# Two-layer hybrid encoder on one core: x's last split placed behind a bank sum, one weight placed ahead of the token sums

## The chip, the cores and the metric

The kernel runs on one core of one Trainium2 chip. The metric is the device time of one execution in microseconds (us), lower is better. Three executions of the kernel before are known, and one more that the hardware profiler took.

## The reference, cut to what matters

```python
# x is (1, 256, 2048) float32, D_FF = 5632, two layers
for layer in range(2):
    h = rms_norm(x, mix_norm_g[layer])
    x = x + (conv_attention_mixer(h, ...) if layer == 0 else short_conv_mixer(h, ...))
    h = rms_norm(x, ffn_norm_g[layer])
    x = x + (silu(h @ w_gate[layer]) * (h @ w_up[layer])) @ w_down[layer]
```

Layer 0 mixes with a causal convolution (31 taps) beside banded attention, layer 1 with a short gated convolution, `y = W_out(B * conv_w3(C * h))`. Everything is float32, and nearly all of the time is dense products of 256 tokens with weights read once from HBM.

## The kernel before, in words

**Two parts of every number.** TensorE multiplies in a reduced form of float32, so each operand is cut into a high part (a rounded copy) and a low part (the rest). A product is three matmuls: high by high, high by low, low by high. ScalarE makes the high part of every weight (`highs`, L1150, the copy at L1168), VectorE or GpSimd the low part (`lows`, L1590, at L1597; GpSimd's `low`, L614, at L618).

**Slots.** The weights go through in slots, numbered over the whole program: 128 x 1024 elements (two K tiles of 512 columns), or 128 x 1536 for a slot of a combined product. There is a ring of four places for high and low parts (`RING = 4`): the high part of slot s waits until TensorE has used slot s - 4 (`w_used`, in `high`), and SyncE loads a slot into a raw place when the low part of the load four before it is made (`place_free`, L483). Up to the first FFN unit and in the down projections, odd slots have their low part made on GpSimd and even ones on VectorE (`Plan.job`); in a unit all are VectorE's (`Plan.unit`).

**Units.** The gate and the up projection of one block of 512 columns (and the two column groups of the short convolution's input projection) are a unit of 17 slots, o to o + 16. Part of the K tiles is multiplied by a fast 2x2 scheme with seven block products in place of eight: slots o, o + 1, o + 3, o + 5, o + 6, o + 9 and o + 12 are such products (`product`, L724: 3 K tiles x 3 matmuls = 9 matmuls), with sums of weights (`remake`, L1991, the subtraction at L1994, four in a unit) and sums of x's parts. The other ten are plain (`rest`, L736: 2 K tiles x 2 token blocks x 3 = 12 matmuls). Products that share a PSUM bank are taken out and added by VectorE (`bank_sum`, L1998). The first of these sums, `u2_ready`, has read bank `pairs[2][0]` after product o + 6, and TensorE's product o + 9 writes that bank again, so it waits for `u2_ready`.

**Entries.** A unit that comes right behind a residual sum is an entry with a norm: unit (0, 0), unit ("sc", 0) and unit (1, 0), three in the program. There the last of four blocks of x is only just added up. TensorE transposes it between slots o + 2 and o + 3, VectorE multiplies it by the gains (L1611) and takes its low parts (L1616) in `x_split` (L1604), with ScalarE's high parts in between (`x_highs`, L1204, at L1179). TensorE wants x's last block ahead of slot o + 11. ScalarE then takes the squares of that block for the norm (`x_squares`, L1222).

**The end of the down projection.** `down` of layer 0's last chunk gives two blocks of x to the next entry while its third job (first slot d[2] = 343) runs. `sums_second` (L1641) splits the second block and makes the token sums for the 2x2 scheme, with ScalarE's `sums_highs_second` (L1198). Job d[2] has slots 343 to 350, and slot 351 is the first of the fourth job, d[3].

Every engine has its instructions in an order written out by hand, and waits on semaphores only. An engine that waits holds everything written behind it. The parts that matter here:

```python
product(o + 6, a, ...)                      # TensorE, L1022 on
rest(o + 7, ...); rest(o + 8, ...)
pe.wait_ge(u2_ready, n + 1)
product(o + 9, a, ...)
rest(o + 10, ...)
if norm is not None:
    x_split(norm, 3)                        # waits for x's last low part
rest(o + 11, ...)
```

Of the kernel before, what the change touches and what calls it, by code (L numbers as in the profile page):

```python
# [117 lines left out]
def encoder_kernel(nc, x_in, w_in, w_out, sc_in, sc_out, w_gate, w_up, w_down, cols_in, tables_in, out):  # L118
# [6 lines left out]
    NJ = D // NB  # L125
# [138 lines left out]
    with ExitStack() as ctx:  # L264
# [876 lines left out]
        def _(act):  # L1141
# [8 lines left out]
            def highs(s_from, s_to):  # L1150

                for o in range(s_from, min(s_to, SLOTS)):
                    if o in LOAD:
                        act.wait_ge(w_loaded[LOAD[o] % RING], 16 * (LOAD[o] // RING + 1))
                    else:
                        n, i = UNIT_BASE.index(UNIT_OF[o]), o - UNIT_OF[o]
                        if i in MADE:
                            act.wait_ge(t_made, 4 * n + MADE[i])
                        else:
                            act.wait_ge(s_loaded[PRODUCT_PLACES[i]], 16 * (n + 1))  # L1160
                    high(o)
# [319 lines left out]
            def unit(layer, i, at, before=None, norm=None, gate_before=None):  # L1481

                n, o, _ = UNIT[(layer, i)]
                highs(at, o + 3)
                if gate_before is not None:
                    bg_out(gate_before)
                highs(o + 3, o + 4)
                if before is not None:
                    silus(layer, before)
                snapshot(n, o)  # L1490
                highs(o + 4, o + 7)
                highs(o + 7, o + 8)
                if before is not None:
                    y_highs(layer, before)
                highs(o + 8, o + 9)
                if gate_before is not None:
                    z_highs(gate_before)
                if norm is not None:
                    x_highs(norm, NJ - 1)
                highs(o + 9, o + 12)  # L1500
                if norm is not None:
                    x_squares(NJ - 1)
                highs(o + 12, o + 16)
                if norm is not None:
                    norm_root(norm)
                highs(o + 16, o + 17)
                if norm is not None:
                    act.wait_ge(rstd_ready, norm + 1)
                return o + 17

            def down(layer, ch, at, norm_after=None):

                u0, u1 = CHUNKS[ch]
                n = chunk_slots(ch)
                d = [JOB[("down", layer, ch, nb)][0] for nb in range(NJ)]
                highs(at, d[0] + 4)
                silus(layer, u1 - 1)
                highs(d[0] + 4, d[1] + 4)
                y_highs(layer, u1 - 1)
                if norm_after is None:  # L1520
                    end = d[3] + n
                    highs(d[1] + 4, end)
                    return end
                highs(d[1] + 4, d[2] + 5)
                sums_highs_first(norm_after)
                x_squares(0)
                highs(d[2] + 5, d[2] + 8)
                sums_highs_second(norm_after)
                x_squares(1)
                highs(d[2] + 8, d[3] + 7)  # L1530
                x_highs(norm_after, 2)
                x_squares(2)
                return d[3] + 7
# [47 lines left out]
        def _(dve):  # L1581
# [56 lines left out]
                if norm == 2:  # L1638
                    sum_low(("a21", norm), xA_hi[:, :, :], xA_lo[:, :, :], raw0[:, 1, 0:SK, :])

            def sums_second(norm):  # L1641
                done = 4 * (norm - 1)
                for t in range(TT):
                    n, bank, _ = GROUP[("x", norm, 1, t)]
                    dve.wait_ge(t_ready, n + 1)
                    dve.wait_ge(lo_ready, LOW[("s3", norm)] + 1)
                    nc.vector.tensor_tensor(scaled[:, t, :, :], bank4(bank), gain(norm, 1),
                                            ALU.mult).then_inc(t_read[bank], 1)
                for t in range(TT):
                    _, bank, uses = GROUP[("x", norm, 1, t)]  # L1650
                    dve.wait_ge(t_read[bank], uses + 1)
                nc.vector.tensor_tensor(raw0[:, 1, 0:SK, :], raw0[:, 1, 0:SK, :], scaled[:, 1, 0:SK, :],
                                        ALU.add).then_inc(x_sum_ready, 1)
                dve.wait_ge(x_sum_ready, done + 2)
                nc.vector.tensor_tensor(raw0[:, 0, 0:SK, :], raw0[:, 1, 0:SK, :], raw0[:, 0, 0:SK, :],
                                        ALU.subtract).then_inc(x_sum_ready, 1)
                dve.wait_ge(x_sum_ready, done + 3)
                nc.vector.tensor_tensor(sums[:, 1, 0:SK, :], scaled[:, 0, 0:SK, :], raw0[:, 0, 0:SK, :],
                                        ALU.subtract).then_inc(x_sum_ready, 1)
                for t in range(TT):  # L1660
                    sum_low(("x", norm, 1, t), xT_hi[:, BK:2 * BK, tok(t)], xT_lo[:, BK:2 * BK, tok(t)],
                            scaled[:, t, :, :])
                sum_low(("s1", norm), xT_hi[:, 0:SK, tok(1)], xT_lo[:, 0:SK, tok(1)], raw0[:, 1, 0:SK, :])
                sum_low(("s2", norm), xS_hi[:, 0, :, :], xS_lo[:, 0, :, :], raw0[:, 0, 0:SK, :])
                dve.wait_ge(x_sum_ready, done + 4)
                sum_low(("s4", norm), xS_hi[:, 2, :, :], xS_lo[:, 2, :, :], sums[:, 1, 0:SK, :])
# [359 lines left out]
            def unit(layer, i, at, before=None, after=None, norm=None, gate_before=None):  # L2026

                n, o, uses = UNIT[(layer, i)]
                lows(at, o + 2)
                dve.wait_ge(s_loaded[2], 16 * (n + 1))  # L2030
                remake(n, 1, 0, 2, 0)
                lows(o + 2, o + 3)
                if before is not None:
                    gate_sums(layer, before)
                if after is not None:
                    after()
                lows(o + 3, o + 4)
                if before is not None:
                    multiply(layer, before)
                else:  # L2040
                    lows(o + 4, o + 5)
                dve.wait_ge(t_made, 4 * n + 1)
                remake(n, 2, 0, 1, 0)
                if before is not None:
                    lows(o + 4, o + 5)
                lows(o + 5, o + 7)
                dve.wait_ge(t_made, 4 * n + 2)
                remake(n, 3, 2, 1, 2)
                lows(o + 7, o + 8)
                if before is not None:  # L2050
                    y_lows(layer, before)
                if gate_before is not None:
                    gate_products(gate_before)
                lows(o + 8, o + 9)
                if gate_before is not None:
                    gate_lows(gate_before)
                if norm is not None:
                    x_split(norm, NJ - 1)
                lows(o + 9, o + 10)
                remake(n, 4, 3, 3, 0)  # L2060
                dve.wait_ge(w_used, o + 7)
                if n:
                    dve.wait_ge(gated_ready, n)
                bank_sum(snap[:, 1, :], pairs[2][0], snap[:, 0, :]).then_inc(u2_ready, 1)
                lows(o + 10, o + 11)
                dve.wait_ge(u2_ready, n + 1)
                if n:
                    dve.wait_ge(mixed_ready, n)
                bank_sum(snap[:, 2, :], pairs[2][1], snap[:, 1, :]).then_inc(w_sum_ready, 1)
                lows(o + 11, o + 13)  # L2070
                dve.wait_ge(w_used, o + 10)
                dve.wait_ge(w_sum_ready, n + 1)
                bank_sum(snap[:, 1, :], pairs[2][0], snap[:, 1, :]).then_inc(u3_ready, 1)
                lows(o + 13, o + 14)
                dve.wait_ge(u3_ready, n + 1)
                bank_sum(snap[:, 3, :], pairs[2][1], snap[:, 1, :]).then_inc(pair_read[2], 1)
                lows(o + 14, o + 16)
                if norm is not None:
                    norm_stats(norm)
                lows(o + 16, o + 17)  # L2080
                up_sums(layer, i)
                return o + 17
# [9 lines left out]
            def down(layer, ch, at, norm_after=None):  # L2092
# [20 lines left out]
                lows(d[2] + 3, d[2] + 5)  # L2113
                sums_first(norm_after)
                lows(d[2] + 5, d[2] + 8)
                sums_second(norm_after)
                lows(d[2] + 8, d[3] + 3)
                add_down(layer, ch, 2, d[3])
                lows(d[3] + 3, d[3] + 7)
                x_split(norm_after, 2)  # L2120
# [174 lines left out]
```

## Time and profile before

| what | value |
|---|---|
| three executions | 2094.84, 2096.84, 2097.55 us (median 2096.84) |
| the profiled execution | 2092.85 us |
| its span, first to last instruction | 2091.0 us |
| outside the span | 1.85 us |
| TensorE busy | 2061.4 us, 99% |
| VectorE busy | 1462.6 us, 70% |
| ScalarE busy | 1113.9 us, 53% |
| GpSimd busy | 470.7 us, 23% |
| granted TensorE clock, mean | 0.998 |

In the profile PE is TensorE, PEld its weight load, DVE VectorE, ACT ScalarE, POOL GpSimd, SP SyncE. A row of the timeline has the start in us from the span's start, the busy time in us, engine, line, operation and tiles, a count where equal ones in succession are merged, and in brackets the idle time ahead of it and what ended that. Matmuls overlap: each is shown with 0.39 us though the next starts about 0.23 us later, so lost time on PE is read from the distance of starts.

### The profile page before, as it was taken

To read this page: it belongs to the slowest core of one execution; us is meant where nothing else is said; L and a number is where in the kernel's file an instruction comes from. 1 tells how busy PE (TensorE), PEld (TensorE's weight loads), DVE (VectorE), ACT (ScalarE), POOL (GpSimd) and SP (SyncE) were. 2 spreads that over 40 slices of the span, in tenths; PEclk is the share of its full clock that TensorE was granted. 3 is DMA by queue.
4 is the path that set the end of the run, shared out by engine and by line. 5 is a ranking of instruction groups with operands and counts; after the bars stand their busy time and mean duration, and the time that the engine had idled before them with its cause. 6 is when DMAs were issued, how large, how long until landed. Compare 5 with 4: busy or idle time off the path is not lost.

```text
span 2091.0 us, 24352 instructions
## 1 busy us (share of the span) xinstructions
PE 2061.4 (99%) x9598; PEld 1717.4 (82%) x9598; DVE 1462.6 (70%) x1468; ACT 1113.9 (53%) x1265; POOL 470.7 (23%) x260
## 2 busy tenths in 40 slices
PE   9999899999999999999999999999999999999999
PEld 8888777888888888888888888888888888888887
DVE  5786879955887358873776884578738984389832
ACT  6677566544555445554554554455545554455542
POOL 3776630022000420014211014400140003300033
PEclk9999999999999999999999999999999999999999
DMA  7543455556565565645666555566465555655554
GB/s 250 164 130 110 143 202 171 181 181 212 185 229 170 187 214 194 237 150 175 210 207 199 160 192 189 178 214 234 151 225 197 174 191 191 240 181 181 191 191 162
DMA packets 208450, 394.30 MB, mean 189 GB/s; under 512 B 11344, under 2 KB 21968, under 8 KB 208336
## 3 DMA queue, kind: packets, MB, share of 16 engines
q1 hardware_dynamic: 207760, 392.21, 56.5%
q8 instruction: 76, 1.25, 0.2%
q10 hardware_dynamic: 576, 0.53, 0.1%
q14 instruction: 38, 0.31, 0.0%
HBM read 390.60 MB, written 2.10 MB: 188 GB/s over the span
## 4 chain that ended last, share of the span: by engine, by line
PE 89%; DVE 4%; issue 4%; ACT 2%; POOL 1%; DVEq 0%; ACTq 0%; POOLq 0%
PE pair L664 11%; PE pair L666 11%; PE pair L665 11%; PE pair L747 11%; PE pair L745 11%; PE pair L746 11%; PE pair L730 6%; PE pair L732 6%; PE pair L731 6%; PE tbank L760 2%; DVE w_lo L1597 1%; DVE pair L1752 1%; ACT w_hi L1168 1%; POOL cv L630 1%; DVE s_raw L1994 0%
## 5 line engine op out<-in xcount | busy, mean ns | idle before, releaser
L1168 ACT ACTIVATE w_hi<-w_raw 128x1024 fp32r<-128x1024 f32 x584 | 616.7, 1059 | 612.0 <-PE pair L666 306.6
L1597 DVE TENSOR_TENSOR w_lo<-w_raw,w_hi 128x1024 fp32r<-128x1024 f32 x425 | 539.0, 1270 | 403.1 <-ACT w_hi L1168 402.3
L618 POOL TENSOR_TENSOR w_lo<-w_raw,w_hi 128x1024 fp32r<-128x1024 f32 x159 | 388.1, 2442 | 1605.1 <-ACT w_hi L1168 1605.0
L745 PE MATMUL pair<-w_hi,xT_hi 128*128 128x512 f32 x1040 | 404.7, 389 | 0.4 <-DVE w_lo L1597 0.4
L747 PE MATMUL pair<-w_hi,xT_lo 128*128 128x512 f32 x1040 | 404.7, 389 | 0.0
L746 PE MATMUL pair<-w_lo,xT_hi 128*128 128x512 f32 x1040 | 404.6, 389 | 0.0
L1168 ACT ACTIVATE w_hi<-s_raw 128x1536 fp32r<-128x1536 f32 x182 | 270.9, 1489 | 182.0 <-PE pair L747 125.3
L1597 DVE TENSOR_TENSOR w_lo<-s_raw,w_hi 128x1536 fp32r<-128x1536 f32 x182 | 318.5, 1761 | 62.9 <-ACT w_hi L1168 62.8
L664 PE MATMUL pair<-w_hi,yT_hi 128*128 128x512 f32 x704 | 274.9, 390 | 1.0 <-POOL w_lo L618 1.0
L666 PE MATMUL pair<-w_hi,yT_lo 128*128 128x512 f32 x704 | 274.1, 389 | 0.0
L665 PE MATMUL pair<-w_lo,yT_hi 128*128 128x512 f32 x704 | 273.9, 389 | 0.0
L745 PEld LDWEIGHTS pair<-w_hi,xT_hi 128*128 128x128 f32 x1040 | 195.2, 188 | 41.3 <-DVE w_lo L1597 0.8
L746 PEld LDWEIGHTS pair<-w_lo,xT_hi 128*128 128x128 f32 x1040 | 195.2, 188 | 40.6
L747 PEld LDWEIGHTS pair<-w_hi,xT_lo 128*128 128x128 f32 x1040 | 195.2, 188 | 40.5
L1994 DVE TENSOR_TENSOR s_raw<-s_raw 128x1536 f32<-128x1536 f32 x104 | 182.3, 1752 | 0.0
L664 PEld LDWEIGHTS pair<-w_hi,yT_hi 128*128 128x128 f32 x704 | 132.2, 188 | 28.4 <-issue 1.4
L666 PEld LDWEIGHTS pair<-w_hi,yT_lo 128*128 128x128 f32 x704 | 132.1, 188 | 27.6
L665 PEld LDWEIGHTS pair<-w_lo,yT_hi 128*128 128x128 f32 x704 | 132.2, 188 | 27.2
L1998 DVE TENSOR_TENSOR snap<-pair,snap 128x512 f32<-128x512 f32 x156 | 134.9, 865 | 24.6 <-PE pair L747 24.6
L730 PE MATMUL pair<-w_hi,xT_hi 128*128 128x512 f32 x312 | 123.6, 396 | 0.0
L732 PE MATMUL pair<-w_hi,xT_lo 128*128 128x512 f32 x312 | 121.8, 390 | 0.0
L731 PE MATMUL pair<-w_lo,xT_hi 128*128 128x512 f32 x312 | 121.3, 389 | 0.0
(198 smaller groups left out, 2561.6 us busy)
## 6 DMA issues: line engine op xcount, KB each, us to landing
w_raw<-in_w_down SPq DMA_DIRECT2D x176, 512.0 KB, 4.1
w_raw<-in_w_up SPq DMA_DIRECT2D x110, 512.0 KB, 6.5
w_raw<-in_w_gate SPq DMA_DIRECT2D x110, 512.0 KB, 3.8
w_raw<-in_sc_in SPq DMA_DIRECT2D x72, 512.0 KB, 4.4
s_raw<-in_w_gate SPq DMA_DIRECT2D x44, 768.0 KB, 8.1
s_raw<-in_w_up SPq DMA_DIRECT2D x44, 768.0 KB, 8.4
w_raw<-in_w_in SPq DMA_DIRECT2D x52, 512.0 KB, 4.1
w_raw<-in_w_out SPq DMA_DIRECT2D x32, 512.0 KB, 3.6
```

The costliest lines, as they stand in the source:

```text
L618: nc.gpsimd.tensor_tensor(w_lo[at], raw(o), w_hi[at].bitcast(F32), ALU.subtract).then_inc(w_lo_pool, 1)
L664: nc.tensor.matmul(o, hi(k, t), w_hi[:, r, kk, :], start=first, stop=False)
L665: nc.tensor.matmul(o, hi(k, t), w_lo[:, r, kk, :], start=False, stop=False)
L666: mm = nc.tensor.matmul(o, lo(k, t), w_hi[:, r, kk, :], start=False, stop=end)
L730: nc.tensor.matmul(bank, hi[:, k, :], w_hi[:, r, k, :], start=(start and k == 0), stop=False)
L731: nc.tensor.matmul(bank, hi[:, k, :], w_lo[:, r, k, :], start=False, stop=False)
L732: mm = nc.tensor.matmul(bank, lo[:, k, :], w_hi[:, r, k, :], start=False, stop=(stop and k == SK - 1))
L745: nc.tensor.matmul(b, x_hi(k, t), w_hi[:, r, kk, :], start=(first[t] and kk == 0), stop=False)
L746: nc.tensor.matmul(b, x_hi(k, t), w_lo[:, r, kk, :], start=False, stop=False)
L747: mm = nc.tensor.matmul(b, x_lo(k, t), w_hi[:, r, kk, :], start=False, stop=end)
L1168: nc.scalar.activation(w_hi[:, o % RING, tiles_of(o), :], raw(o), ACT.Copy).then_inc(w_hi_ready, 1)
L1597: nc.vector.tensor_tensor(w_lo[at], raw(o), w_hi[at].bitcast(F32), ALU.subtract).then_inc(w_lo_dve, 1)
```

## The change

At entries with a norm, ScalarE makes the high parts of o + 9 and o + 10 ahead of x's high parts instead of behind them. VectorE no longer splits x between the low parts of o + 8 and o + 9: low part o + 9, the bank sum with `u2_ready` and low part o + 10 come first, then x's split, then the fourth `remake`, which stood ahead of the bank sum. At units without a norm nothing changes. In layer 0's last down projection ScalarE makes one weight more (slot 351) ahead of the high parts of the second block and the token sums, and VectorE's order has that slot's low part ahead of the sums' low parts.

```diff
 # ScalarE, unit
-                highs(o + 8, o + 9)
+                highs(o + 8, o + 9 if norm is None else o + 11)
                 if gate_before is not None:
                     z_highs(gate_before)
                 if norm is not None:
                     x_highs(norm, NJ - 1)
-                highs(o + 9, o + 12)
+                highs(o + 9 if norm is None else o + 11, o + 12)
 # ScalarE, down
-                highs(d[2] + 5, d[2] + 8)
+                highs(d[2] + 5, d[2] + 9)
                 sums_highs_second(norm_after)
                 x_squares(1)
-                highs(d[2] + 8, d[3] + 7)
+                highs(d[2] + 9, d[3] + 7)
 # VectorE, sums_second
-            def sums_second(norm):
+            def sums_second(norm, between=None):
...
+                if between is not None:
+                    between()
                 for t in range(TT):
                     sum_low(("x", norm, 1, t), xT_hi[:, BK:2 * BK, tok(t)], xT_lo[:, BK:2 * BK, tok(t)],
                             scaled[:, t, :, :])
 # VectorE, unit
-                if norm is not None:
-                    x_split(norm, NJ - 1)
                 lows(o + 9, o + 10)
-                remake(n, 4, 3, 3, 0)
+                if norm is None:
+                    remake(n, 4, 3, 3, 0)
                 dve.wait_ge(w_used, o + 7)
                 if n:
                     dve.wait_ge(gated_ready, n)
                 bank_sum(snap[:, 1, :], pairs[2][0], snap[:, 0, :]).then_inc(u2_ready, 1)
                 lows(o + 10, o + 11)
+                if norm is not None:
+                    x_split(norm, NJ - 1)
+                    remake(n, 4, 3, 3, 0)
 # VectorE, down
-                sums_second(norm_after)
-                lows(d[2] + 8, d[3] + 3)
+                sums_second(norm_after, lambda: lows(d[2] + 8, d[2] + 9))
+                lows(d[2] + 9, d[3] + 3)
```

## Rows read from the trace of the kernel before

**Rows 1.** The page: TensorE's busy time, and the main DMA queue (packets, MB, share)

```profile
PE 2061.4 (99%) x9598; PEld 1717.4 (82%) x9598; DVE 1462.6 (70%) x1468; ACT 1113.9 (53%) x1265; POOL 470.7 (23%) x260
...
q1 hardware_dynamic: 207760, 392.21, 56.5%
```

**Rows 2.** Waits of PE: who waited for whom, us in total, times, longest

```profile
PE pair L730 <- DVE snap L1998: 2.5, 3, 2.0
```

**Rows 3.** Timeline of PE, first entry, end of slot o + 8 to o + 10

```profile
336.01 0.39 PE L747 MATMUL pair<-w_hi,xT_lo 128*128 128x512 f32 x1
338.38 0.50 PE L730 MATMUL pair<-w_hi,xS_hi 128*128 128x512 f32 x1 [1.99 <-DVE snap L1998]
...
340.56 0.39 PE L745 MATMUL pair<-w_hi,xT_hi 128*128 128x512 f32 x1
```

**Rows 4.** Timeline of PE, second and third entry, around slot o + 9

```profile
1041.80 0.39 PE L730 MATMUL pair<-w_hi,xS_hi 128*128 128x512 f32 x1
...
1049.05 0.39 PE L747 MATMUL pair<-w_hi,xT_lo 128*128 128x512 f32 x1
1049.70 0.50 PE L730 MATMUL pair<-w_hi,xS_hi 128*128 128x512 f32 x1 [0.26 <-DVE snap L1998]
...
1051.90 0.40 PE L745 MATMUL pair<-w_hi,xT_hi 128*128 128x512 f32 x1
...
1401.41 0.50 PE L730 MATMUL pair<-w_hi,xS_hi 128*128 128x512 f32 x1 [0.26 <-DVE snap L1998]
```

**Rows 5.** Timeline of DVE, first entry, lows of o + 7 to the bank sum

```profile
328.66 2.36 DVE L1597 TENSOR_TENSOR w_lo<-w_raw,w_hi 128x1024 fp32r<-128x1024 f32 x2
330.93 1.29 DVE L1611 TENSOR_TENSOR scaled<-tbank,cols 128x512 f32<-128x512 f32 x2
...
334.30 1.76 DVE L1597 TENSOR_TENSOR w_lo<-s_raw,w_hi 128x1536 fp32r<-128x1536 f32 x1 [0.68 <-ACT w_hi L1168]
335.97 1.75 DVE L1994 TENSOR_TENSOR s_raw<-s_raw 128x1536 f32<-128x1536 f32 x1
337.64 0.68 DVE L1998 TENSOR_TENSOR snap<-pair,snap 128x512 f32<-128x512 f32 x1
```

**Rows 6.** Timeline of ACT, first entry: x's highs, squares, the high of o + 12

```profile
331.66 1.23 ACT L1179 ACTIVATE xT_hi<-scaled 128x512 fp32r<-128x512 f32 x2 [3.62 <-DVE scaled L1611]
...
336.06 0.61 ACT L1225 ACTIVATE junk<-xs 128x512 f32<-128x512 f32 x1
...
338.09 1.47 ACT L1168 ACTIVATE w_hi<-s_raw 128x1536 fp32r<-128x1536 f32 x1
```

**Rows 7.** Timeline of DVE, second entry: the low of slot o + 8

```profile
1041.11 1.23 DVE L1597 TENSOR_TENSOR w_lo<-w_raw,w_hi 128x1024 fp32r<-128x1024 f32 x1 [0.68 <-ACT w_hi L1168]
```

**Rows 8.** Timeline of PE, layer 0's last down projection, slot 350 to 351

```profile
1003.14 0.39 PE L666 MATMUL pair<-w_hi,yT_lo 128*128 128x512 f32 x1
1004.50 0.47 PE L664 MATMUL pair<-w_hi,yT_hi 128*128 128x512 f32 x1 [0.97 <-POOL w_lo L618]
```

**Rows 9.** Timeline of ACT, the same stretch: highs 348 to 350, sums, highs from 351

```profile
990.16 2.96 ACT L1168 ACTIVATE w_hi<-w_raw 128x1024 fp32r<-128x1024 f32 x3
996.46 1.23 ACT L1179 ACTIVATE xT_hi<-scaled 128x512 fp32r<-128x512 f32 x2 [3.33 <-DVE scaled L1647]
...
1000.83 3.90 ACT L1168 ACTIVATE w_hi<-w_raw 128x1024 fp32r<-128x1024 f32 x4
```

**Rows 10.** Timeline of POOL, the same stretch: lows of 349, then of 351 and 353

```profile
992.25 2.49 POOL L618 TENSOR_TENSOR w_lo<-w_raw,w_hi 128x1024 fp32r<-128x1024 f32 x1 [6.01 <-ACT w_hi L1168]
1001.97 5.73 POOL L618 TENSOR_TENSOR w_lo<-w_raw,w_hi 128x1024 fp32r<-128x1024 f32 x2 [7.23 <-ACT w_hi L1168]
```

**Rows 11.** Timeline of DVE, the same stretch: low 350, first token sum, low 352

```profile
993.15 2.67 DVE L1597 TENSOR_TENSOR w_lo<-w_raw,w_hi 128x1024 fp32r<-128x1024 f32 x1 [0.67 <-ACT w_hi L1168]
...
997.12 0.56 DVE L1652 TENSOR_TENSOR gated<-gated,scaled 128x384 f32<-128x384 f32 x1
...
1002.87 2.56 DVE L1597 TENSOR_TENSOR w_lo<-w_raw,w_hi 128x1024 fp32r<-128x1024 f32 x1 [1.39 <-ACT w_hi L1168]
```

## The prediction

> **What bounds the kernel now.** The page first: TensorE is busy 99% of the span [rows 1], so only time in which it stands still, or work taken from it, can move the end. The change takes no work from it and adds none. The views to read are therefore the waits of PE, then the timelines around each. The list of waits has one line on the unit's products: three waits at L730 for the bank sum, 2.5 us in total, the longest 2.0 [rows 2]. The program has three entries with a norm, so this is one wait in each, at slot o + 9. The timeline shows them at 338.38, 1049.70 and 1401.41 us [rows 3, 4]. The other wait that the change can touch stands at 1004.50, where slot 351 waits for GpSimd's low part [rows 8].
>
> Busy time hides part of a loss, since the matmuls overlap, so I read distances of starts. From 1041.80 to 1049.05 there are 32 steps (9 matmuls of o + 6, 12 each of o + 7 and o + 8, less one): 7.25 / 32 = 0.2266 us a matmul [rows 4]. A product takes 9 x 0.2266 = 2.04 us, a plain slot 12 x 0.2266 = 2.72.
>
> **The four losses.**
> - First entry: 338.38 - 336.01 = 2.37, less one step of 0.23: 2.14. The product then takes 340.56 - 338.38 = 2.18 where 2.04 is the rule: 0.14 more [rows 3]. Together 2.28.
> - Second entry: 0.65 - 0.23 = 0.42, and 1051.90 - 1049.70 = 2.20, so 0.16 more [rows 4]. Together 0.58.
> - Third entry: the same idle time, 0.26 [rows 4]. I take 0.58 again.
> - Slot 351: 1004.50 - 1003.14 - 0.23 = 1.13 [rows 8]. The slower steps behind it I take like the others, at half to all of 0.15: 0.1. Together 1.23.
>
> The sum is 4.67, and this is the most the edits can bring by these rows. Of it 4.1 are the gaps themselves and 0.56 the slow steps behind them, of which I did not see a cause. They could stay (below: 0) or go whole (0.56). I take all of it, as each of these four follows a gap.
>
> **Does the first entry's wait go, and what is late next?** Why it waits: VectorE is free at 330.93, then does x's split, whose last low part ends 0.68 before 334.30, at 333.62, so 2.7 us, then waits for the high part of o + 9 that ScalarE made behind x's, then 1.67 for that slot's low part and 1.67 for the remake, and only then the bank sum at 337.64, 0.68 [rows 5]. The new order, worked out from TensorE running on: o + 9 would start at 336.01 + 0.23 = 336.24, o + 10 at 338.28, o + 11 at 341.00, o + 12 at 343.72. Backwards, o + 8 starts at 333.52, o + 7 at 330.80 and o + 6 at 328.76.
> - ScalarE makes the high part of o + 9 once o + 5 is used (about 328.9) in time in which it stood idle 3.62 us ahead of 331.66 [rows 6]: ready about 330.4. The high of o + 10 follows once o + 6 is used, 331.0 to 332.0.
> - VectorE: low o + 9 from 330.93 to 332.6. Its bank sum needs o + 6 used (331.0): done 333.3. TensorE wants it at 336.24, so 2.9 us are to spare and the wait goes.
> - Low o + 10 to 334.4 (1.13 each by the pair at 328.66 [rows 5]). x's split 2.7: 337.1. Remake 1.67: 338.8. The second bank sum 0.68: 339.5. Low o + 11: 340.6, with its high part made behind x's, about 337.2. TensorE wants o + 11 at 341.00: **0.4 us to spare, the tightest place**. x's low parts, that o + 11 also needs, are there at 337.1.
> - ScalarE's squares take 338.09 - 336.06 = 2.03 and the high of o + 12 1.47 [rows 6]: from 337.2 to 340.7. Low o + 12 is done at 342.4, wanted at 343.72. Two more slots with 1.5 us or more to spare follow, and the third bank sum (0.68) beside them.
>
> The moved steps issue no DMA. SyncE's queue is past them by semaphores: the next unit's first loads want the fourth remake, but the load ahead of them in that queue wants low o + 11, which VectorE makes later than the remake in both orders. Low o + 10 is earlier than before, low o + 11 at 340.6 within 0.5 us of where it was. GpSimd has no slot in a unit.
>
> **Second and third entry.** Here VectorE has low o + 8 done at 1041.11 + 1.13 = 1042.24 [rows 7]. o + 6 starts at 1041.80 [rows 4], so o + 9 would start at 1041.80 + 2.04 + 5.44 = 1049.28 and o + 11 at 1054.04. The high of o + 9 needs o + 5 used, 1042.0: made at 1043.5. Low 1045.2, bank sum 1045.9 (3.4 to spare), low o + 10 1047.0, split 1049.7, remake 1051.4, second sum 1052.1, low o + 11 1053.2: 0.8 to spare. The wait goes in both.
>
> **Slot 351.** Its high part stood behind the sums' high parts and the squares, first of four from 1000.83 [rows 9]; GpSimd started at 1001.97 and took 2.4 [rows 10]. In the new order ScalarE takes it behind 350. It needs 347 used: TensorE starts 348 at 1003.37 - 3 x 2.72 = 995.2 at the latest, so it runs from at latest 995.2 to 996.3, in the 3.33 us in which ScalarE stood idle ahead of 996.46 [rows 9]. GpSimd makes the low part by 998.7; TensorE wants it at 1003.37. The wait goes and 352 is late next. VectorE's half of the edit does nothing: 351 is odd and GpSimd's, as the wait's releaser shows [rows 8], and `lows` skips such slots; the gain is ScalarE's order alone.
>
> How GpSimd and VectorE meet: VectorE's low 350 took 2.67 beside GpSimd's from 992.25, and low 352 took 2.56 beside the one at 1001.97 [rows 10, 11], where the same shape takes 1.13 to 1.2 alone. Both end 1.1 behind GpSimd's end: VectorE stood until GpSimd was through. The rule in the Trainium skill, SBUF — State Buffer, "Who interferes with whom", says it so: the shared port pair is an exclusive lock for a whole instruction. It speaks against moving GpSimd's work beside the sums. By it the first token sum (997.12, two SBUF operands [rows 11]) is held up to 998.7; without it nothing would move. Costed: all behind it shifts 1.6, ScalarE's highs to 1002.4, the high of 352 (now the first) to 1003.4, its low part to 1004.6, wanted at 1003.37 + 2.72 = 1006.1. With 1.5 to spare I cost it at 0; held a full 2.4, still 0.
>
> **The sum.** The profiled execution took 2092.85 (span 2091.0 and 1.85 around it). 2092.85 - 4.67 = 2088.2. The median of the three runs is 4.0 above the profiled one; TensorE's waits here are set by order and not by chance, so I take the same 4.7 from the median: **2092.1 us**, 0.22% less. About 0.2% (4.2 us) is what a measurement of this kernel can tell from no change, and the forecast is just over it.
>
> **The rivals.**
> - *The wait moves to o + 11* in the first entry, where 0.4 us are to spare. For it: VectorE goes without a pause from 330.9 to 340.6, and each semaphore on the way that I did not count eats the slack. Against it: in the second entry it is 0.8. Lateness of 1 us past the slack, and nothing elsewhere, leaves 3.7 us: 2093.1.
> - *GpSimd's hold costs slot 352.* If GpSimd starts just at the first token sum and ScalarE's and VectorE's queues slip another 1 to 2 us behind it, slot 352 waits up to what 351 did: the gain is 4.67 - 1.2 = 3.5, 2093.4.
> - *The transfers set the pace*, and a wait taken from TensorE returns as one for data: 2096.8, no change. The main queue's transfers fill 56.5% of the span [rows 1], and no wait of PE names a DMA, which speaks against it. SBUF — State Buffer of the Trainium skill, "A bandwidth-pool intuition that's wrong (but worth ruling out)", says HBM is almost always the end-to-end bottleneck; this trace does not agree for this kernel, at 99% TensorE and 56.5% transfers.
> - *Slower:* ScalarE gets x's high parts one plain slot later than I count, since two weights, each bound to a slot that TensorE must leave first, now stand ahead of them. Everything from the split on is then 2.72 late, and o + 11 waits 2.72 - 0.4 = 2.3 in the first entry and 1.9 in the others, 6.1 and 0.4 of slow steps: 6.5 against the 4.7 won, 2098.6. It decides from 2.1 to 2.4 us of lateness an entry; for 0.2% slower it takes some 3.7.
>
> **How the numbers follow.** Forecast 0.62; wait at o + 11 0.14; slot 352 0.10; transfers 0.05; slower 0.06; small remainder 0.03, counted as no change. The forecast is over 4.2 by only 0.5, and the slow steps may stay, so I give 0.52 of its 0.62 to faster, with 0.03 of the rivals' smallest forms. Slower by over 0.2% gets 0.04. Faster 0.55, same 0.41, slower 0.04. Range: the forecast and the first two rivals stand at 2092.1 to 2093.4, the bounds of the slow steps reach 2092.7; the three runs before lie up to 2.0 below and 0.7 above their median, so I go 1.9 below the forecast and 2.4 above the worse of these rivals: 2090.2 to 2095.8. It leaves out no change and slower.
>
> **What the profile after would show.** Right: no wait at L730 for the bank sum; the distance into o + 9 is 0.23 in all three entries; POOL's low of 351 lies around 996 to 998 and slot 351 starts 0.23 behind 350; low o + 11 ends 0.4 to 0.8 ahead of its slot; the span is 2086.3. Wrong: waits at L745 for a low part at o + 11, at L664 in slot 352, or waits for a DMA; or none of the waits and still no shorter span, which would mean that TensorE's steps take longer elsewhere.

## The result and the profile after

The changed kernel takes 2089.72 us (median of 22 runs, 2087.79 to 2094.78) against 2095.16 of before (22 runs, 2091.41 to 2102.40): ratio 0.9976, 95% interval 0.9968 to 0.9985, so 3.1 to 6.7 us less. It is faster, as forecast. The middle value, 0.24%, is over the 0.2% that the prediction asked for, but the interval runs from 0.15% to 0.32%, so that it is over 0.2% is likely and not shown. The time lies 0.5 us below the range that was given. The level of the kernel before had been taken from three runs, at 2096.84.

The profiled execution after has a span of 2088.7 us, 2.3 less than before, where the prediction had 2086.3. This view is the waits of PE behind the start of the first entry (who waited for whom, us in total, times, longest):

```profile
PE pair L745 <- DVE w_lo L1597: 0.4, 1, 0.4
PE pair L730 <- DVE w_lo L1597: 0.2, 1, 0.2
```

The three waits for the bank sum [rows 2] and the one for slot 351 [rows 8] are gone; what is left are two short ones at o + 1 and o + 2 of the first entry. The timeline of PE, first entry, from the end of o + 8 to the start of o + 11, then slot 350 to 351 of the down projection, then o + 9 in the second entry:

```profile
338.34 0.39 PE L747 MATMUL pair<-w_hi,xT_lo 128*128 128x512 f32 x1
338.56 0.39 PE L730 MATMUL pair<-w_hi,xS_hi 128*128 128x512 f32 x1
...
340.60 0.39 PE L745 MATMUL pair<-w_hi,xT_hi 128*128 128x512 f32 x1
...
343.32 0.39 PE L745 MATMUL pair<-w_hi,xT_hi 128*128 128x512 f32 x1
...
1003.18 0.39 PE L666 MATMUL pair<-w_hi,yT_lo 128*128 128x512 f32 x1
1003.41 0.39 PE L664 MATMUL pair<-w_hi,yT_hi 128*128 128x512 f32 x1
...
1047.88 0.39 PE L747 MATMUL pair<-w_hi,xT_lo 128*128 128x512 f32 x1
1048.10 0.39 PE L730 MATMUL pair<-w_hi,xS_hi 128*128 128x512 f32 x1
```

The distance into o + 9 is 0.22 to 0.23 us where it was 2.37 and 0.65 [rows 3, 4], and the product takes 340.60 - 338.56 = 2.04, so the slow steps behind the gap went with it. The timeline of DVE in the same entry:

```profile
333.31 1.75 DVE L1597 TENSOR_TENSOR w_lo<-s_raw,w_hi 128x1536 fp32r<-128x1536 f32 x1
334.98 0.68 DVE L2000 TENSOR_TENSOR snap<-pair,snap 128x512 f32<-128x512 f32 x1
335.58 1.21 DVE L1597 TENSOR_TENSOR w_lo<-w_raw,w_hi 128x1024 fp32r<-128x1024 f32 x1
336.71 1.28 DVE L1611 TENSOR_TENSOR scaled<-tbank,cols 128x512 f32<-128x512 f32 x2
338.10 1.29 DVE L1616 TENSOR_TENSOR xT_lo<-scaled,xT_hi 128x512 fp32r<-128x512 f32 x2
339.31 1.75 DVE L1996 TENSOR_TENSOR s_raw<-s_raw 128x1536 f32<-128x1536 f32 x1
340.98 0.68 DVE L2000 TENSOR_TENSOR snap<-pair,snap 128x512 f32<-128x512 f32 x1
341.58 1.21 DVE L1597 TENSOR_TENSOR w_lo<-w_raw,w_hi 128x1024 fp32r<-128x1024 f32 x1
```

The bank sum is done at 335.66, 2.9 us ahead of o + 9, and low o + 11 at 342.79, 0.53 ahead of o + 11 at 343.32. In the second entry low o + 11 is done at 1051.89 and o + 11 starts at 1052.86, so 0.97 us are to spare:

```profile
1050.68 1.21 DVE L1597 TENSOR_TENSOR w_lo<-w_raw,w_hi 128x1024 fp32r<-128x1024 f32 x1
...
1052.86 0.39 PE L745 MATMUL pair<-w_hi,xT_hi 128*128 128x512 f32 x1
```

For the down projection, GpSimd and then VectorE:

```profile
995.73 2.41 POOL L618 TENSOR_TENSOR w_lo<-w_raw,w_hi 128x1024 fp32r<-128x1024 f32 x1 [0.96 <-ACT w_hi L1168]
```

```profile
995.78 1.27 DVE L1647 TENSOR_TENSOR scaled<-tbank,cols 128x512 f32<-128x512 f32 x2
997.16 1.39 DVE L1652 TENSOR_TENSOR gated<-gated,scaled 128x384 f32<-128x384 f32 x1
998.58 0.56 DVE L1655 TENSOR_TENSOR gated<-gated 128x384 f32<-128x384 f32 x1
```

Low 351, on GpSimd, now lies beside the token sums on VectorE. The products that read PSUM (L1647) keep their 1.27 us, the first sum of two SBUF operands takes 1.39 in place of 0.56 [rows 11] and ends 0.4 behind GpSimd.

**Where the rest of the time is.** Four waits were worth 4.67, yet the spans differ by 2.3. The last matmul of the first entry's slot o starts at 314.86 before and at 317.23 after, 2.37 later, in a part that no edit touches; from there to the end of the span it is 1776.15 before and 1771.47 after, 4.68 less. Two numbers of each profile tell the cases apart below: that matmul's start, called the **head**, and the stretch from it to the end of the span, the **tail**.

### The profile page after: what moved, and what is told of

It is laid out like the page before. It is cut to its first block, busy times and chain, and to the rows that moved or that the text cites. A ratio compares the mean times of both kernels' runs of the same rounds, so it can differ in the third digit from the quotient of the medians.

```text
span 2088.7 us, 24352 instructions
## 1 busy us (share of the span) xinstructions
PE 2061.8 (99%) x9598; PEld 1718.1 (82%) x9598; DVE 1463.3 (70%) x1468; ACT 1113.8 (53%) x1265; POOL 472.6 (23%) x260
## 4 chain that ended last, share of the span: by engine, by line
PE 91%; issue 3%; DVE 3%; ACT 2%; POOL 1%; DMA 0%; SPq 0%; DVEq 0%; ACTq 0%; POOLq 0%
PE pair L664 12%; PE pair L666 12%; PE pair L665 12%; PE pair L745 11%; PE pair L747 11%; PE pair L746 11%; PE pair L732 6%; PE pair L730 6%; PE pair L731 6%; PE tbank L760 2%; DVE pair L1754 1%; POOL cv L630 1%; DVE w_lo L1597 1%; ACT w_hi L1168 1%; PE pair L811 0%
## 5 line engine op out<-in xcount | busy, mean ns | idle before, releaser
L664 PE MATMUL pair<-w_hi,yT_hi 128*128 128x512 f32 x704 | 274.8, 390 | 0.0
L664 PEld LDWEIGHTS pair<-w_hi,yT_hi 128*128 128x128 f32 x704 | 132.2, 188 | 27.1
L730 PE MATMUL pair<-w_hi,xT_hi 128*128 128x512 f32 x312 | 123.6, 396 | 0.0
```

The source lines that it names most:

```text
L664: nc.tensor.matmul(o, hi(k, t), w_hi[:, r, kk, :], start=first, stop=False)
L730: nc.tensor.matmul(bank, hi[:, k, :], w_hi[:, r, k, :], start=(start and k == 0), stop=False)
```

## The experiments

All eleven profiles of the experiments with the two first ones, in us, the clock as a mean over the span. Head and tail are good to about 0.01, the span is rounded to 0.1:

```
kernel                               head    tail     span    clock
before                              314.86  1776.15  2091.0   0.998
before, second profile              318.85  1776.15  2095.0   0.996
before, third profile               314.10  1776.14  2090.2   0.998
after                               317.23  1771.47  2088.7   0.996
after, second profile               314.49  1771.48  2086.0   0.998
after, third profile                315.21  1770.44  2085.6   0.998
entries only                        313.90  1772.73  2086.6   0.998
down projection, ScalarE only       318.81  1774.96  2093.8   0.996
ScalarE's order only                316.20  1777.04  2093.2   0.997
three sums of delay                 317.30  1775.09  2092.4   0.997
five sums of delay                  316.17  1783.49  2099.7   0.995
third block                         316.37  1769.02  2085.4   0.998
third block, second profile         322.99  1770.32  2093.3   0.994
```

**The two kernels again.** No edit. The changed kernel, with times:

> The changed kernel once more, beside the runs of before. Theory (four waits gone, 4.7 us, all of it inside the stretch from the first entry to the end; the rest of the difference to the forecast lies in the level of the runs and in the stretch ahead of the first entry): ratio 0.9978, and from the first entry's slot o + 1 to the end of the span 1771.5 us within 0.3, as in the first profile after, whatever the stretch ahead takes. Rival (the 5.4 us between the medians are a real gain, larger than the four waits): that stretch comes out shorter than 1771 again and again, or the ratio stays at 0.9974 or below with a narrow interval.

Measured: ratio 0.9970, interval 0.9956 to 0.9984, 2089.80 against 2095.41; the tail 1771.48. The tail repeats within 0.01 us while the head is 2.7 shorter than in the first profile after. The interval holds 0.9978, so nothing asks for a gain beyond the four waits; nor does it shut a larger one out.

Then one profile each, to see whether before loses more in some executions:

> The kernel before, for a second profile. Theory A (the level of a run is set ahead of the first entry): from the last matmul of the first entry's slot o to the end 1776.1 us, or some 1.3 less if its groups of transposes are the shorter ones; slot o itself starts anywhere from 312 to 321 us, later the lower the granted clock of the whole is. Theory B (the gap of 2.1 us at o + 9 sometimes brings a stretch of slow steps, as in the kernel with five sums, so that before loses more than 4.7 in some executions): that stretch is 1.5 us or more longer, with steps of 0.42 us behind 338.

> The kernel before, for a third profile; the same two expectations as for the second.

> The changed kernel, for a third profile. Both theories: 1771.5 us from the last matmul of slot o to the end (or 1770.2 with the shorter transposes), no slow steps in the entries; the start of slot o between 312 and 321 us with the granted clock.

Measured: tails 1776.15 and 1776.14, so theory A in these two, and no slow steps behind the gap at o + 9 in either. None of the slowest executions of before (up to 2102.8 us) has a profile, so theory B is not shut out for those. After: 1770.44, an execution with the shorter transposes that are told of below. The heads of before are 318.85 and 314.10, 4.8 apart, the lower clock with the longer head.

**The entries alone**, the down projection undone in the changed kernel:

```diff
-                highs(d[2] + 5, d[2] + 9)
+                highs(d[2] + 5, d[2] + 8)
                 sums_highs_second(norm_after)
                 x_squares(1)
-                highs(d[2] + 9, d[3] + 7)
+                highs(d[2] + 8, d[3] + 7)
```

> The changed kernel with ScalarE's part of the down projection undone: slot 351's high part stands behind the token sums again. Theory: the wait of 1.0 us at slot 351 is back, 1.2 us with the slow steps; the three entries stay free of the wait for the bank sum; from the first entry to the end 1772.7 us. Rival (the parts lean on each other, because slot 351 early also helps the entry behind): the second entry gets a wait back.

Measured: ratio 0.9981 (0.9966 to 0.9996); tail 1772.73; the waits of PE behind the head:

```profile
PE pair L664 <- POOL w_lo L618: 1.0, 1, 1.0
PE pair L745 <- DVE w_lo L1597: 0.4, 1, 0.4
PE pair L730 <- DVE w_lo L1597: 0.2, 1, 0.2
```

The wait at slot 351 is back, 1.26 us of tail with it, and the entries keep all of their 3.4. The parts don't lean on each other.

**ScalarE's half of the down projection alone**, in the kernel before:

```diff
-                highs(d[2] + 5, d[2] + 8)
+                highs(d[2] + 5, d[2] + 9)
                 sums_highs_second(norm_after)
                 x_squares(1)
-                highs(d[2] + 8, d[3] + 7)
+                highs(d[2] + 9, d[3] + 7)
```

> The kernel before with nothing but ScalarE's one weight more ahead of the token sums; VectorE's code is untouched. Theory: VectorE's half of that edit is empty, so this alone brings all of the 1.2 us: no wait at slot 351, the three waits at o + 9 as before (2.5 us of idle time); from the first entry to the end 1774.9 us. Rival: without VectorE's half the wait stays or comes back at slot 352, 1776.1 us.

Measured: tail 1774.96, 1.19 less than before; ratio 0.9990 (0.9977 to 1.0003), too small to be clear in the times by itself; the waits at L730 unchanged at 2.5, and none at L664. VectorE's code is that of before here, and the whole gain at slot 351 is there, so VectorE's half of the edit brings nothing: slot 351 is GpSimd's.

**ScalarE's order in the units alone**, in the kernel before:

```diff
-                highs(o + 8, o + 9)
+                highs(o + 8, o + 9 if norm is None else o + 11)
...
-                highs(o + 9, o + 12)
+                highs(o + 9 if norm is None else o + 11, o + 12)
```

> The kernel before with ScalarE's new order in the units alone (highs of o + 9 and o + 10 ahead of x's highs at entries with a norm), VectorE and the down projection as before. Theory (the gain is VectorE's order; ScalarE's part is only what lets VectorE follow it): first entry 0.6 us better, as low o + 9 no longer waits 0.68 for its high part; second and third entry 1.1 worse each, because x's highs now stand behind the high of o + 10, which TensorE's slot o + 6 holds back, and VectorE's split waits for them. From the last matmul of the first entry's slot o to the end of the span 1777.7 us, against 1776.1 of before. Rival (ScalarE's order carries the gain): below 1774.

Measured: ratio 1.0001 (0.9989 to 1.0014); tail 1777.04, in an execution with the shorter transposes (1.3), so 1778.3 beside the others: 2.2 more than before, where 1.6 had been expected (the first entry gains 0.4, the other two lose 1.3 each). The waits for the bank sum are 4.7 us in place of 2.5, 1.56 in the first entry and 1.55 in the second:

```profile
PE pair L730 <- DVE snap L1998: 4.7, 3, 1.6
```

ScalarE in the second entry, the high of o + 9 and of o + 10, then x's:

```profile
1042.47 1.49 ACT L1168 ACTIVATE w_hi<-s_raw 128x1536 fp32r<-128x1536 f32 x1 [0.98 <-PE pair L732]
1044.51 1.06 ACT L1168 ACTIVATE w_hi<-w_raw 128x1024 fp32r<-128x1024 f32 x1 [0.55 <-PE pair L732]
1045.48 1.14 ACT L1179 ACTIVATE xT_hi<-scaled 128x512 fp32r<-128x512 f32 x2
```

and VectorE, whose split waits 2.17 us in the middle:

```profile
1042.67 1.28 DVE L1611 TENSOR_TENSOR scaled<-tbank,cols 128x512 f32<-128x512 f32 x2
1046.12 1.29 DVE L1616 TENSOR_TENSOR xT_lo<-scaled,xT_hi 128x512 fp32r<-128x512 f32 x2 [2.17 <-ACT xT_hi L1179]
```

The mechanism of the forecast's slower rival is real: x's highs stand behind a weight that TensorE's slot o + 6 holds back. With VectorE in its old order that costs 1.3 us in the second entry. In the changed kernel, where VectorE wants the two weights first anyway, the wait is gone. So ScalarE's edit brings nothing by itself; it lets VectorE follow its new order, and the gain comes with that. VectorE's new order with ScalarE's old one was not run.

**A delay by hand.** In the changed kernel, sums that nobody reads on VectorE ahead of the split, at entries with a norm; n is 3 or 5:

```diff
                 lows(o + 10, o + 11)
                 if norm is not None:
+                    for r in range(n):
+                        nc.vector.reduce_sum(pad[:, r:r + 1], xs[:, 0, blk(0)], AX_X)
                     x_split(norm, NJ - 1)
```

> The changed kernel with three sums over 128 x 512 elements, whose result nobody reads, on VectorE ahead of x's split at the three entries: some 1.8 us of delay. Theory (o + 11 is the tightest place, 0.53 us to spare in the first entry and 0.97 in the others by the profile after): waits at o + 11 of 1.3, 0.8 and 0.8 us, with slow steps 3.4 us in all: 1774.9 from the last matmul of slot o to the end. Rival (slack is larger than read, or the delay is caught up elsewhere): under 1 us in all; or another place breaks first, a wait at o + 12 or o + 13.

Measured: three sums take 336.76 to 338.55, 1.8 us. PE waits 1.21, 0.79 and 0.79 at o + 11, tail 1775.09 (expected 1774.9), ratio 1.0004 (0.9992 to 1.0015). The first of these waits:

```profile
344.77 0.47 PE L745 MATMUL pair<-w_hi,xT_hi 128*128 128x512 f32 x1 [1.21 <-DVE w_lo L1597]
```

The slack is what the profile after said, o + 11 is the place that breaks, and 1.8 us of extra work on an engine that is busy 70% give back 3.6 of the 4.7.

> The same with five such sums, some 3.0 us of delay at each entry. Theory: waits at o + 11 of 2.5, 2.0 and 2.0 us, 7.0 with slow steps, 1778.5 from the last matmul of slot o: the whole gain is lost and the kernel is slower than before by 2.3 us, ratio 1.001. This is the forecast's slower rival made by hand. Rival: it costs under 4.7 and stays faster than before.

Measured: ratio 1.0032 (1.0017 to 1.0047), tail 1783.49. The waits are as expected, 2.42 and twice 1.98, but the tail is 5.0 longer than the 1778.5 expected. PE in the first entry, around o + 11:

```profile
342.02 0.39 PE L747 MATMUL pair<-w_hi,xT_lo 128*128 128x512 f32 x1
344.83 0.47 PE L745 MATMUL pair<-w_hi,xT_hi 128*128 128x512 f32 x1 [2.42 <-DVE w_lo L1597]
345.14 0.39 PE L746 MATMUL pair<-w_lo,xT_hi 128*128 128x512 f32 x1
345.37 0.40 PE L747 MATMUL pair<-w_hi,xT_lo 128*128 128x512 f32 x1
345.60 0.39 PE L745 MATMUL pair<-w_hi,xT_hi 128*128 128x512 f32 x1
345.83 0.59 PE L746 MATMUL pair<-w_lo,xT_hi 128*128 128x512 f32 x1
346.22 0.63 PE L747 MATMUL pair<-w_hi,xT_lo 128*128 128x512 f32 x1
346.64 0.63 PE L745 MATMUL pair<-w_hi,xT_hi 128*128 128x512 f32 x1
```

and the windows of the same stretch (length, busy of PE, PEld, DVE, ACT and POOL, granted clock, DMA share, GB/s):

```profile
342.00:345.80 3.80, 1.38 (x6) 0.86 (x5) 3.55 (x4) 3.74 (x8) 0.00 (x0) 1.00 0.01 3
345.80:349.20 3.40, 3.40 (x9) 2.61 (x8) 3.40 (x5) 1.00 (x2) 0.00 (x0) 0.51 0.90 310
```

One microsecond after TensorE resumes, the granted clock falls to its lower level, 0.51 (1.2 GHz of 2.4), for 3.4 us, in which a step takes 0.42 us. From 345.83 to 349.20 there are eight steps, 3.37 us where 8 x 0.2266 = 1.81 is the rule: 1.56 more. The same happens in all three entries. Behind the gap the matmuls lose 1.73, 1.74 and 1.71 us, of which 0.1 to 0.15 follow any gap: the half clock costs 1.6 us an entry, 4.8 of the missing 5.0.

**The same remedy one place earlier**, in the changed kernel, where the two short waits are left. ScalarE makes o + 1's high part ahead of x's third block, before the first entry:

```diff
                 after = s0 + SH * nb + 2
-                highs(at, after + 3)
-                at = after + 3
+                at_next = after + (4 if nb == NJ - 1 else 3)
+                highs(at, at_next)
+                at = at_next
```

> The changed kernel, and ahead of the first entry ScalarE makes one weight more (o + 1) before x's third block, in the 4 us in which it stands idle there. Theory (the same remedy holds at the next wait): the two waits at o + 1 and o + 2 of the first entry go, 0.33 + 0.55 in the distances and some 0.25 of slow steps behind them; 1.1 us less than the changed kernel, from the first entry's slot o to the end. Rival: GpSimd's or VectorE's order there makes a new wait, no gain.

Measured: ratio 0.9966 (0.9953 to 0.9978), 2088.28 against 2095.41, where the changed kernel has 2089.80 on the same chip; both waits at the first entry gone (the extra distance of 0.27 us some 9 us ahead of it, in the conv_out job, is there in the changed kernel too). The tail, though, is 2.45 shorter than the changed kernel's, not 1.1. From one group of transposes to the next, the entry's interval is 1.18 shorter, and every other is too, by 0.03 to 0.04: a unit's 42.41 is 42.37. So it ran again:

> The kernel with one weight more ahead of x's third block once more. Its first profile is 2.44 us shorter from the first entry on than the changed kernel, 1.16 at the entry itself and 1.3 in about 0.04 us less at each of 39 groups of transposes all over the program, which the edit doesn't touch. Theory (those 1.3 belong to that execution): here 1770.3 us from the last matmul of slot o, periods of 42.41 us in a unit. Rival (they belong to the kernel, by where its code or data lie): 1769.0 and periods of 42.37 again.

Measured: tail 1770.32, units of 42.41, ratio 0.9976 (0.9965 to 0.9988). The edit is worth 1771.47 - 1770.32 = 1.15 us of tail, and the other 1.3 belonged to that execution. This kernel beats both, by its profiles, though its two ratios differ by 2 us, and by times alone it can't be told from the changed kernel.

## Why the prediction was right and where it failed

**The step that failed is the level.** The prediction took the sum from "the median of the three runs", 2096.84, because "TensorE's waits here are set by order and not by chance". That holds for the waits. It does not hold for the level: over 22 runs before has 2095.16, 1.7 lower. The forecast less that is 2090.5, which lies in the range; measured is 2089.72. The rest, 0.8, is well inside what the interval of 3.1 to 6.7 us leaves open, and where it comes from stays open too. Against the 22 runs the gain that was forecast, 4.67, holds; the number that it was taken from does not. The span went the same way: 2086.3 was forecast and 2088.7 came, 2.4 more, and the head of that execution is 2.37 longer than the one of before, which the forecast had taken as given. The range failed with the same step: it went 1.9 below the forecast, after the three runs' own spread, while 22 runs spread from 2091.4 to 2102.4, and nothing was put aside for the error of a median of three.

**Where the spread comes from.** The tails of like kernels agree within 0.02 us or differ by 1.0 to 1.3, the heads run from 313.9 to 323.0. The longest head has the lowest clock in the table. The granted clock's own records give the time at its lower level within each head: 6.8 us in the five heads of 313.9 to 315.2, 10.2 in the three of 316.2 to 316.4, 13.7 in 317.23, 317.30 and 318.81, 17.1 in 318.85 and 23.9 in 323.0. So 17 us more at half clock go with some 8.5 us more of head. The windows of the longest head, with the same columns as above, against before's third profile:

```profile
80.00:120.00 40.00, 36.19 (x154) 28.39 (x152) 39.35 (x59) 24.79 (x41) 32.93 (x29) 0.91 0.47 144
120.00:160.00 40.00, 36.72 (x265) 34.12 (x265) 31.16 (x57) 31.07 (x73) 24.34 (x23) 0.91 0.38 109
...
240.00:280.00 40.00, 34.81 (x139) 27.87 (x138) 33.45 (x61) 24.43 (x38) 15.59 (x15) 0.91 0.35 114
```

```profile
80.00:120.00 40.00, 35.18 (x166) 27.93 (x166) 39.19 (x66) 26.75 (x44) 35.84 (x30) 1.00 0.52 158
120.00:160.00 40.00, 38.06 (x309) 36.01 (x308) 33.09 (x53) 32.71 (x77) 26.55 (x25) 1.00 0.39 120
...
240.00:280.00 40.00, 34.83 (x153) 28.24 (x152) 30.32 (x53) 23.97 (x36) 14.52 (x12) 1.00 0.43 137
```

In a window of 40 us a clock of 0.91 is some 7 us at half speed. The head is attention and convolution, where TensorE waits often. What decides in which execution the clock falls wasn't tried. The Trainium skill, TensorE: Matmul & The Clock Gate, Part 1, says that the point at which the clock rises at the start of matmul work shifts by some 500 ns from run to run. What the heads show goes beyond such a shift: the same kernel, before, has 6.8 us at the lower level in one head and 17.1 in another.

**The sum.** 4.67 forecast from the trace; the tails say 1776.15 - 1771.47 = 4.68 (means of three and of two, like with like). Entries 3.44 by sum and 1776.15 - 1772.73 = 3.42 measured; slot 351 1.23 by sum and 1.19 to 1.26 measured. The slow steps went whole, as taken: they belong to the gap. Their cause is still unknown.

**The schedule.** Bank sum in the first entry 2.9 us to spare, measured 2.9. At o + 11 0.4 and 0.8 forecast, 0.53 and 0.97 measured; the forecast counted busy time for the sums where the distance of starts, 0.60, was right. GpSimd's low 351 was put at 996.3 to 998.7 "at latest" and came at 995.73 to 998.14; the token sums shifted 0.9, not 1.6. The first token sum was held beside low 351. The Trainium skill, SBUF — State Buffer, "Who interferes with whom", says that a VectorE instruction with two SBUF inputs contends with a GpSimd instruction that reads SBUF, and one with at most one SBUF input does not. This trace agrees, with the 1.39 us of the first token sum and the untouched 1.27 of the products read from PSUM. The hold cost nothing, as low 352 was done at 1004.0 for a slot at 1006.1.

**The rivals.** No wait at o + 11 or at 352. No wait of PE on the changed entries names a DMA, and the time fell with TensorE's waits, so transfers don't set the pace. The Trainium skill, SBUF — State Buffer, "A bandwidth-pool intuition that's wrong (but worth ruling out)", says that HBM is almost always the end-to-end bottleneck; that does not fit this kernel. The slower rival did not come. Its price counted gaps of 2.3 and twice 1.9 us and 0.4 of slow steps. At gaps a little longer, 2.58 and twice 2.14, each cost another 1.6 us of half clock, so five sums made the kernel 7.3 us slower than before in the tail, where the waits with the usual slow steps would give 2.4. So the rival's price was too low at these gaps; whether it was at 1.9 was not run.

## What to carry to other kernels

Where one engine is busy 99% of the time and its order is by hand, read the distances of its starts at each wait and add the slow steps behind it: here the sum held to a tenth of a microsecond. Move the work that it waits for into idle time that the helper shows, and count its new slack against the first slot that needs what was moved back. Compare profiles by a stretch that begins behind the noisy part, and give the level of a time from few runs its own share of the range: here it was worth as much as a third of the change. Here a slack of half a microsecond was enough, but overrunning it by 2.1 to 2.6 us cost 1.75 times the gaps, 12.0 us for 6.9, where gaps of 1.4 and twice 0.95 us cost 3.6 for 3.3.

## What the runs showed of the hardware that had not been expected

- After gaps of 2.58 and twice 2.14 us (distance less one step) at o + 11, the granted clock fell to 0.51 for 3.4 us, starting 1 us after TensorE resumed. After gaps of 2.14 and twice 2.19 us at o + 9, in three profiles of before, it stayed at 1.00. Length of the gap alone doesn't decide; what does stays open.
- Executions come in two kinds, by the groups of transposes: units of 42.41 us or of 42.37 to 42.38, about 1.0 to 1.3 us of tail. Three of thirteen profiles have the shorter one (after's third, ScalarE's order only, third block's first), with three different kernels, and the same kernel shows either. The cause stays open.
- The gaps read here, 0.42 us and more, are each followed by a step of 0.31 to 0.34 us and some of 0.23 to 0.24, 0.1 to 0.17 us in all, at full granted clock.
- Time at the lower granted clock goes with most of the spread between this kernel's profiles: 6.8 to 23.9 us of it in the first 314 to 323 us, and a head longer by about half of what is added.
